# Hybrid decoder step: the samples' recurrence moved ahead among the output gate's projections, with its loads, its stores and the place of its states

**Trace summary.** One profiled execution on the slowest core, in us unless ns is written; L12 is line 12 of the kernel. 1 busy time (PEld: TensorE's weight loads), 2 busy tenths in 40 slices (PEclk: granted clock), 3 DMA queues, 4 the chain that ended last, 5 costly groups with the idle time before them and its releaser, 6 DMA issues.

```text
span 1112.5 us, 12044 instructions
## 1 busy us (share of the span) xinstructions
PE 1053.8 (95%) x5208; PEld 466.2 (42%) x5208; DVE 269.9 (24%) x529; ACT 173.6 (16%) x415; POOL 24.7 (2%) x63
## 2 busy tenths in 40 slices
PE   7999999999999999999999989898999899999997
PEld 6767855343433434343433324242434343434332
DVE  5657535211121202020202002121212020202013
ACT  3571004120101111010101102020201010101013
POOL 3000012000000000000000000000000000000000
PEclk9999999999999999999999999999999999999999
DMA  9942479999999999999999999999999999999993
GB/s 300 361 172 76 158 274 402 404 427 428 428 428 426 429 426 428 427 428 427 428 428 428 428 427 428 428 428 427 429 427 428 429 426 430 425 428 427 428 418 133
DMA packets 50634, 431.81 MB, mean 388 GB/s; under 512 B 5151, under 2 KB 15943, under 8 KB 24881
## 3 DMA queue, kind: packets, MB, share of 16 engines
q1 hardware_dynamic: 48560, 428.41, 92.5%
q0 software_dynamic: 608, 2.04, 0.6%
q10 hardware_dynamic: 1408, 0.54, 0.2%
HBM read 427.50 MB, written 3.48 MB: 387 GB/s over the span
## 4 chain that ended last, share of the span: by engine, by line
PE 62%; DMA 34%; DVE 2%; issue 2%; ACT 1%; DVEq 0%; SPq 0%
DMA ring<-in_expert_w 33%; PE ps L1883 29%; PE ps L1940 9%; PE ps L1501 6%; PE ps L1801 3%; PE ps L1479 2%; PE ps L1780 2%; PE ps L1627 2%; PE ps L1569 1%; PE ps L1790 1%; PE ps L1856 1%; PE ps L1721 1%; DMA ring<-in_x_prompt 1%; PE ps L1912 0%; ACT mem L841 0%
## 5 line engine op out<-in xcount | busy, mean ns | idle before, releaser
L1883 PE MATMUL ps<-ring,mem 128*64 128x512 f32 x2048 | 460.3, 598 | 20.7 <-DMA ring<-in_expert_w 20.7
L1883 PEld LDWEIGHTS ps<-ring,mem 128*64 128x64 f32 x2048 | 146.2, 137 | 303.0 <-issue 302.6
L1940 PE MATMUL ps<-ring,mem 128*64 128x512 f32 x1024 | 223.7, 594 | 4.1 <-ACT mem L841 3.7
L1295 DVE TENSOR_TENSOR mem<-mem,ps 128x1024 f32<-128x1024 f32 x30 | 36.6, 1221 | 451.3 <-PE ps L1801 417.1
L1940 PEld LDWEIGHTS ps<-ring,mem 128*64 128x64 f32 x1024 | 72.4, 137 | 143.7 <-issue 136.8
L1501 PE MATMUL ps<-ring 128*128 128x266 f32 (+1 forms) x320 | 77.3, 399 | 2.0 <-DVE ring L963 1.5
L846 ACT ACTIVATE mem<-ps 128x264 f32<-128x264 f32 x16 | 6.3, 391 | 448.7 <-PE ps L1856 448.7
L1780 PEld LDWEIGHTS ps<-mem 128*128 128x128 f32 x600 | 65.4, 173 | 13.4 <-issue 12.2
L1780 PE MATMUL ps<-mem 128*128 128x128 f32 x600 | 70.1, 276 | 0.0
L1501 PEld LDWEIGHTS ps<-ring 128*128 128x128 f32 x320 | 60.8, 194 | 16.5 <-issue 3.9
L1801 PE MATMUL ps<-mem 128*128 128x512 f32 x120 | 60.0, 620 | 0.0
(11 more groups left out here) (295 smaller groups left out, 554.7 us busy)
## 6 DMA issues: line engine op xcount, KB each, us to landing
ring<-in_expert_w SPq DMA_DIRECT2D x182, 2048.0 KB, 39.7
ring<-in_expert_w SPq DMA_DIRECT2D x18, 1024.0 KB, 28.2
ring<-in_w_in SPq DMA_DIRECT2D x6, 2048.0 KB, 21.7
ring<-in_w_out SPq DMA_DIRECT2D x2, 2048.0 KB, 11.3
ring<-in_w_in SPq DMA_DIRECT2D x2, 1024.0 KB, 8.2
ring<-in_state_rec SPq DMA_DIRECT2D x4, 512.0 KB, 10.7
out<-ring SPq DMA_DIRECT2D x4, 512.0 KB, 13.0
ring<-in_expert_w SPq DMA_DIRECT2D x4, 512.0 KB, 23.0
```

Source lines behind the costliest of these rows:

```text
L1295: dve.tensor_tensor(h3[:, m], h3[:, m], ps[:, 4 + 2 * m:6 + 2 * m, :].rearrange("p a n -> p (a n)"), ALU.add)\
L1883: done = mm(ps[CAP * e:CAP * e + CAP, b, :], xgT3[:, t, CAP * e:CAP * e + CAP], ring[:, slot[e], col:col + HALF], start=False, stop=(t == ...
L1940: done = mm(ps[CAP * e:CAP * e + CAP, 4 + half, :], actT3[:, 4 * v + t, CAP * e:CAP * e + CAP], ring[:, slot[e], col:col + HALF], start=(v ...
```

**Old kernel.**

| | before |
|---|---|
| median of 3 runs | 1114.44 us (1114.11 to 1116.13) |
| profiled execution: time, span | 1114.34 us, 1112.5 us |
| granted TensorE clock, mean | 0.995 |
| TensorE (PE) busy | 1053.8 us, 95% |
| VectorE (DVE), ScalarE (ACT) busy | 269.9 us, 173.6 us |
| chain that ended last | PE 62%, DMA 34%, DVE 2% |
| HBM read, written | 427.50 MB, 3.48 MB |

**Computes.**

```python
# f = lb + (1 - lb) * sigmoid(fx);  k = 1 - f       per head, 128 wide
S_new = f[:, None] * S_old + outer(k, v)            # 8 samples x 4 heads x 128 x 128
o     = S_new.T @ q                                 # then RMSNorm per head, times silu(og)
# experts, for all 32 (fp32 weights: 1024x2048 and 1024x1024 each)
a   = x @ w1[e] + b1[e]
out = out + combine[:, e:e+1] * (act(a) @ w2[e] + b2[e])
```

**Change tried.** The states are loaded ahead of the weights of OG, BG and HV. `s0`, `outer` and `os` move forward among the projections of the output gate, so `os` uses other PSUM banks (0 and 1) and its sum over the samples (`osum`) becomes an entry of its own between two later projections. The new states are stored right after the stream's first load, and place 4 is the second place of the stream in place of the sixth.

```diff
-PLACES = [0, 1, 2, 3, 8, 4, 9, 5, 6, 7, 10]
+PLACES = [0, 4, 1, 2, 3, 8, 9, 5, 6, 7, 10]
...
-        SCHEDULE += [("rows", (IV, 1, 0)), ("khat", 0)] + level(1) + [("rows", (IV, 1, 1))] + level(2)
-        SCHEDULE += [("b1", 0), ("rows", (IV, 2, 0)), ("vdiag", 0)] + level(3) + [("rows", (OG, 0, 0)), ("s0", 0)] + level(4)
-        SCHEDULE += [("rows", (OG, 0, 1)), ("s0", 1)] + level(5) + [("rows", (OG, 1, 0)), ("s0", 2)] + level(6)
-        SCHEDULE += [("gate", 0), ("rows", (OG, 1, 1)), ("s0", 3)] + DIAG[1] + [("rows", (OG, 2, 0))] + level(7)
-        SCHEDULE += [("gate", 1), ("gate", 2), ("proj", (BG, 0)), ("outer", 0), ("proj", (HV, 0))] + level(8)
-        SCHEDULE += [("proj", (BG, 1)), ("outer", 1), ("proj", (HV, 1))] + level(9)
-        SCHEDULE += [("proj", (BG, 2)), ("outer", 2), ("qhat", 0), ("proj", (HV, 2))] + level(10) + [("state", 0)]
+        SCHEDULE += [("rows", (IV, 1, 0)), ("khat", 0), ("s0", 0)] + level(1) + [("rows", (IV, 1, 1)), ("s0", 1)] + level(2)
+        SCHEDULE += [("b1", 0), ("rows", (IV, 2, 0)), ("vdiag", 0)] + level(3) + [("rows", (OG, 0, 0)), ("s0", 2), ("outer", 0)]
+        SCHEDULE += level(4) + [("rows", (OG, 0, 1)), ("s0", 3), ("outer", 1)] + level(5) + [("rows", (OG, 1, 0)), ("outer", 2)]
+        SCHEDULE += level(6) + [("gate", 0), ("rows", (OG, 1, 1))] + DIAG[1] + [("rows", (OG, 2, 0)), ("os", 0)] + level(7)
+        SCHEDULE += [("gate", 1), ("gate", 2), ("proj", (BG, 0)), ("proj", (HV, 0))] + level(8)
+        SCHEDULE += [("proj", (BG, 1)), ("osum", 0), ("proj", (HV, 1))] + level(9)
+        SCHEDULE += [("proj", (BG, 2)), ("qhat", 0), ("proj", (HV, 2))] + level(10) + [("state", 0)]
...
-        SCHEDULE += [("proj", (CG, 0))] + level(13) + [("proj", (CG, 1)), ("os", 0), ("proj", (CG, 2))]
+        SCHEDULE += [("proj", (CG, 0))] + level(13) + [("proj", (CG, 1)), ("proj", (CG, 2))]
...
-            sp.dma_start(w_sb[OG], w_group(OG)).then_inc(win_in[OG], 16)
-            sp.dma_start(w_sb[BG], w_group(BG)).then_inc(win_in[BG], 16)
-            sp.dma_start(w_sb[HV], w_group(HV)).then_inc(win_in[HV], 16)
...
             for h in range(HEADS):
                 sp.dma_start(s0[:, h], state_rec[0, :, h].rearrange("b k v -> k b v")).then_inc(s0_in, 16)
+            sp.dma_start(w_sb[OG], w_group(OG)).then_inc(win_in[OG], 16)
+            sp.dma_start(w_sb[BG], w_group(BG)).then_inc(win_in[BG], 16)
+            sp.dma_start(w_sb[HV], w_group(HV)).then_inc(win_in[HV], 16)
...
             load(0)
-            sp.wait_ge(hv_ps, 4)
-            load(1)
-            load(2)
-            sp.wait_ge(cg_ps, 4)
-            load(3)
-            sp.wait_ge(score_sb, len(SCORES))
-            sp.wait_ge(nconv_step, 1)
-            load(4)
             sp.wait_ge(snew_sb, 2 * HEADS)
             for h in range(HEADS):
                 sp.dma_start(new_rec_sample[0, :, h].rearrange("b k v -> k b v"), s0[:, h]).then_inc(state_out, 16)
+            sp.wait_ge(os_ps, HEADS)
+            sp.wait_ge(state_out, 16 * HEADS)
+            load(1)
+            sp.wait_ge(hv_ps, 4)
+            load(2)
+            load(3)
+            sp.wait_ge(cg_ps, 4)
+            load(4)
+            sp.wait_ge(score_sb, len(SCORES))
+            sp.wait_ge(nconv_step, 1)
+            load(5)
             sp.wait_ge(state_sb, 3)
...
-            sp.wait_ge(os_ps, HEADS)
-            sp.wait_ge(state_out, 16 * HEADS)
-            load(5)
             sp.wait_ge(o_ps, 2)
-            sp.wait_ge(os_sb, 1)
             sp.wait_ge(rec_out, 16)
             load(6)
...
-                if what == "recur" and a == 1:
+                if what == "osum":
                     dve.wait_ge(os_ps, HEADS)
...
                 if what == "state":
-                    pe.wait_ge(snew_sb, 2 * HEADS)
+                    pe.wait_ge(os_sb, 1)
...
                 if what == "os":
-                    pe.wait_ge(score_sb, len(SCORES))
+                    pe.wait_ge(snew_sb, 2 * HEADS)
...
-            pe.wait_ge(os_sb, 1)
             mix_samples(True).then_inc(mixc_ps, 1)
```

More of the change, by code:

```diff
@@ L42 @@
 LOADS = 12
-PLACES = [0, 1, 2, 3, 8, 4, 9, 5, 6, 7, 10]
+PLACES = [0, 4, 1, 2, 3, 8, 9, 5, 6, 7, 10]
 SLOTS = len(PLACES)
-LATER_PLACES = [8, 4, 9, 0, 1, 2, 3, 5, 6, 7, 10, 8]
-END_PLACE, JUNK_PLACE = 4, 9
+LATER_PLACES = [3, 8, 9, 0, 4, 1, 2, 5, 6, 7, 10, 3]
+END_PLACE, JUNK_PLACE = 8, 9
 LEVELS = 7
@@ L174, in build_step @@
         fS3 = cut(lb2[:, 256:256 + HEADS * NS], NS)
-        ssum = kkC
+        ssum = vdiag
         hs_parts = [from_(vtok, 512, 512 * g)[0:NS, :] for g in range(3)]
@@ L764, in _ @@
                     exps(SCORES[a][1] + 2)
+                if what == "recur" and a == 0:
+                    act.wait_ge(os_sb, 1)
+                    act.activation(ssum[:, 0:P], oS, ACT.Square, accum_out=ossq[:, 8:9]).then_inc(osq_sb, 1)
                 if what == "recur":
@@ L767, in _ @@
                     act.activation(o_sq3[:, a], ps[:, a, :], ACT.Square).then_inc(osq_sb, 1)
-            act.wait_ge(os_sb, 1)
-            act.activation(ex3[:, 0, 0:P], oS, ACT.Square, accum_out=ossq[:, 8:9]).then_inc(osq_sb, 1)
             act.wait_ge(oss_sb, 2)
@@ L1123, in _ @@
                     last.then_inc(state_sb, 1)
-                if what == "recur" and a == 1:
+                if what == "osum":
                     dve.wait_ge(os_ps, HEADS)
                     link(dve.tensor_tensor(ssum.rearrange("p (b v) -> p b v", b=NS),
-                                           ps[:, 2:4, :].rearrange("p a (b v) -> p (a b) v", v=P),
+                                           ps[:, 0:2, :].rearrange("p a (b v) -> p (a b) v", v=P),
                                            bcast(own.unsqueeze(2), [P, NS, P]), ALU.mult))
@@ L1130, in _ @@
                 if what == "recur":
-                    dve.wait_ge(osq_sb, a + 1)
+                    dve.wait_ge(osq_sb, a + 2)
                     dve.tensor_reduce(ossq[:, 4 * a:4 * a + 4],
@@ L1606, in _ @@
                 if what == "os":
-                    pe.wait_ge(score_sb, len(SCORES))
+                    pe.wait_ge(snew_sb, 2 * HEADS)
                     for h in range(HEADS):
                         for n in range(2):
-                            last = mm(ps[32 * h:32 * h + 32, 2 + n, :], qS3[:, h],
+                            last = mm(ps[32 * h:32 * h + 32, n, :], qS3[:, h],
                                       s0[:, h].rearrange("p b v -> p (b v)")[:, n * 512:(n + 1) * 512],
```

**Outcome.** The edit hardly moved the run time (+0.21%).

| | before | after |
|---|---|---|
| median of 20 runs each | 1115.91 us (1113.72 to 1119.58) | 1118.45 us (1116.74 to 1119.88) |
| ratio, 95% interval | | 1.0021 (1.0015 to 1.0027) |
| profiled execution: time, span | 1114.34, 1112.5 us | 1117.43, 1115.7 us |
| granted TensorE clock, mean | 0.995 | 0.992 |
| first matmul of the first pair | 194.24 us | 197.09 us |

The changed kernel is slower by 0.21%; the medians differ by 2.54 us. Of the page's slices, the fourth, fifth and seventh (between 83 and 194 us) move other amounts than before, and from the ninth on the amounts differ by a few GB/s only.

A forecast was written before the change was run, and what follows sets the result against it. The stream of expert weights bounds the end, which moves with TensorE's front part. No gain from transfers, waits of about 1.1 and 1 us, additions up to 2 us: about 2 us slower, 1116.3 us, range 1113.4 to 1119.6.

The forecast's parts named there:

- slower by over 0.2%: Whole kernel: the time rises by more than 0.2%; chance 0.43, against 0.42 within 0.2% and 0.15 faster.
- The earlier transfers bring nothing: Expert weight stream: transfers end some microseconds sooner, then idle, since TensorE frees the places as before; no gain counted.
- The wait for the value blocks: Before TensorE's first outer product: ScalarE scales two heads' states first, value blocks end near 70.0 us; about 1.1 us stall.
- The wait at the output gate: TensorE waits for VectorE's level and gate; a projection fills only part, the outer product is gone; about 1 us more.
- VectorE's additions of the outer products among the score levels: VectorE's additions, now among the score levels, can cost up to 2 us.
- The other side that the prediction named: First refill, no longer behind the late eleventh load, starts up to 2 us sooner, stalls hidden: 1112.2 us; no separate chance.

**Why the prediction was right.**

The prediction said 1116.3 us with a range of 1113.4 to 1119.6, and a loss of about 2 us; the changed kernel took 1118.45 us against 1115.91, a loss of 2.54 us, ratio 1.0021 (1.0015 to 1.0027). Of the 2.15 us between 1116.3 and 1118.45, 1.47 lie in the starting point: three runs of the kernel before gave 1114.44 us, twenty gave 1115.91. The case that it held likeliest, slower by over 0.2%, came in, but that was in part luck: it stood at 0.43 against 0.42 for a change within 0.2%, the forecast time itself is only 0.17% above the 1114.44 us that it started from, and the measured interval contains the line.

**The main cause is TensorE's front part: the new order opens two waits and lengthens a third, by 2.90 us together, so TensorE starts the first pair of experts 2.85 us later (197.09 us where it was 194.24), and the stream of expert weights is delayed with it.** With the changed schedule alone, all transfers as before, the kernel took 1118.39 us (ratio 1.0021, 1.0012 to 1.0030); with the transfers moved alone, the schedule as before, 1115.56 us (0.9998, 0.9988 to 1.0007); with the changed kernel's three waits filled by reordering, 1115.50 us (0.9998, 0.9989 to 1.0007).

**"The earlier transfers bring nothing": right.** The prediction held that all eleven places of the ring are filled at about the moment when the first refill (the first load into a place that TensorE has freed) is asked for, so that transfers which end sooner only idle sooner. In the changed kernel the DMA engines fell to 72 and 46 GB/s between 180 and 190 us, where they had moved 429 and 436. The last load before the refill did not even come sooner: TensorE releases the eleventh load's place too, and it was issued at 191.92 us where it had been 189.05. The first refill was issued 3.68 us after the first pair's start in the changed kernel and 3.67 us in the kernel before. What follows is a fixed length: the time of the profiled execution less the start of its first pair is 920.10 us before (1114.34 - 194.24), 920.34 us after (1117.43 - 197.09), and between 919.9 and 920.3 us in all six experiments. Within these 0.4 us nothing that the change did to the transfers is left in the time; only the start of the first pair is.

**The wait for the value blocks: right, 1.1 us forecast, 1.25 us measured.** ScalarE now scales two heads' states ahead of the samples' value blocks, which TensorE's first outer product needs; its idle time took in one scaling, not two, and the blocks ended at 69.75 us (forecast: near 70.0).

**The wait at the output gate: right, about 1 us forecast, 1.06 us measured** (1.54 us where 0.48 stood). VectorE needs some 5.1 us from the score level to the gate's last product, and one projection of 3.80 us fills less of it than a projection and an outer product. With the products with q put between the two projections (in the kernel with all three waits filled) the wait is 0.47 us again.

**VectorE's additions of the outer products among the score levels, "up to 2 us": the term was not needed.** No level of the changed kernel waited for them; TensorE shows no idle time ahead of a score level between 56 and 140 us.

**What was missed: 0.59 us ahead of the third CG projection.** In the program all CG projections write one PSUM bank, so each waits until VectorE has taken the result of the last. Before, the products with q (1.94 us of TensorE) stood between the second and the third and hid that; moved ahead, they left two projections side by side. The two forecast waits measured 2.31 us of the 2.90, so a time near the forecast did not show that the list of waits was complete. The prediction looked at where the moved work went, and not at what it had been hiding where it came from. The Trainium skill, page "Perfetto Trace Analysis", section "Optimizing Tensor Performance", has independent matmul groups rotate through different PSUM banks, so that emptying one overlaps the next. This trace agrees with the cost of not doing so, 0.59 us.

**The other side that the prediction named, 1112.2 us because the first refill no longer queues behind a late eleventh load: it did not happen.** With the transfers moved alone the DMA engines moved only 3 GB/s from 180 to 185 us and the time stayed (1115.56 us against 1115.95). The refill waits for TensorE to finish a tile, not for the DMA queue. There was little to queue behind in the first place: in the kernel before, the engines moved 401 GB/s from 197 to 198 us and 82 GB/s in the microsecond after, just as the refill was issued (197.91 us).

**What stays open.** The traces split the loss cleanly: from the keys' transposes (TensorE work at 56 us, ahead of all that the change moves) to the first pair TensorE needs 138.08 us before, 141.15 us after, 139.36 us with only the value blocks' wait left and 139.16 us with only the gate's. The timed medians of kernels with one or two waits filled do not follow as cleanly. With the value blocks' wait alone filled the ratio was 1.0025 (1.0014 to 1.0037); in its profile the granted clock was at half for about 3 us just ahead of the first pair, which cost 1.32 us. With only the value blocks' wait left it was 1.0022 (1.0013 to 1.0032) where the trace speaks for 1.0011. The timed runs of these two kernels also had the lowest granted clock, 0.989 and 0.990 in the mean over their runs, against 0.992 to 0.994 for each of the other kernels. That fits falls ahead of the first pair in more executions, but it does not show them: the fastest run of the first of the two, 1115.81 us, had 0.986. So what each wait is worth rests on single traces; that the three together carry the loss rests on the timed runs. The kernels that decide this, with all three waits and with all three filled, agree with their traces.

**What to carry to other kernels.**

When a ring of buffers is full at the moment its consumer starts, loads that arrive earlier were worth nothing here; ask what the next load waits for, and count only what moves that. When work is moved out of a place, look at the two instructions that become neighbours there: the moved work may have been hiding a wait between them, and a wait opened there delays the engine as much as one opened at the new place. Reading one stretch between two common points (here the keys' transposes and the first pair) separates a difference of 1 us from starts that vary by 2 us between executions.

**What the runs showed of the hardware.**

The granted clock is not the same in each execution of this kernel. Between 10 and 20 us it fell for some microseconds in the kernel before and after (0.73 and 0.68 of full speed from 10 to 15 us) and with only the value blocks' wait left (0.66 from 10 to 20 us), and not in the five other profiles. Just ahead of the first pair it fell to half in one profile, with the value blocks' wait alone filled (196 to 198 us), after waits of 0.41 to 0.50 us that the other profiles have as well without a fall there. Each profile has one to three further falls behind 540 us (stretches of 5 us at 0.66 to 0.93), in part at different places. These cannot be seen in the time: from the first pair on it was 919.9 to 920.3 us in all eight.

The issue of the stores of the new states held SP for 15.41 us in the kernel before (from 147.68 us), for 9.82 us in the changed kernel (from 89.96 us), right behind two loads of 2 MB and behind one, and for 3.92 us with the transfers moved alone (from 112.18 us), when the DMA engines had been idle (0 GB/s from 110 to 112 us). It is the same four transfers of 512 KB. That the loads ahead of the stores are the cause was not tested by itself, and the time did not follow it: ratio 0.9998 (0.9988 to 1.0007) where the issue was shortest.
